# Router products in four column groups, top-2 by pairwise comparison and xs rows stored tile by tile

## What was changed

The router products go to four column groups: product k writes rows 32 (k mod 4) to 32 (k mod 4) + 19 of the bank, so that each group holds a sum over two of the eight k. The copy takes all 128 rows, the transposes are 128 wide, and a reduction adds the four groups while it reads the bank. `first_max` is gone: all 4 x 4 differences in each of the 20 sets of four (per token tile four expert sets and one group set) are compared with a table `beats`, and the count of those that beat an entry is its place; places 0 and 1 are the picks. ACT issues the store of a tile behind the activation of the next. Semaphores are merged in pairs (even_setup, odd_setup).

```diff
+            p_(pool.memset(beats[:, :], TIE))
+            for i in range(1, 4):
+                p_(pool.memset(beats[:, 4 * i:4 * i + i], -BELOW_TIE))
+            p_(pool.memset(beats[:, 0:16:5], BIG))
...
-                    ins = pe.matmul(bank(u)[0:20, :], rw[:, l, k, :], xT[:, k, :], start=(k == 0), stop=(k == KT - 1))
+                    ins = pe.matmul(bank(u)[32 * (k % 4):32 * (k % 4) + 20, :], rw[:, l, k, :], xT[:, k, :], start=(k < 4),
+                                    stop=(k >= 4), skip_group_check=True)
...
-                    ins = pe.transpose(bank(u)[:, 20 * t:20 * t + 20], lgT[:, t * P:(t + 1) * P], ident[0:20, 0:20])
+                    ins = pe.transpose(bank(u)[:, t * P:(t + 1) * P], lgT[:, t * P:(t + 1) * P], ident[:])
...
-                for t in range(TT):
-                    a_(act.activation(xn[:, t, :].rearrange("p (k a) -> p k a", k=KT),
-                                      h[:, t, :].rearrange("p (a k) -> p k a", k=KT), ACT.Copy,
-                                      scale=rstd[:, NORMS[f"ffn_norm{l}"], t:t + 1]), "xs_rows")
-                for t in range(TT):
-                    act.dma_start(xs[l][t * P:(t + 1) * P, :], xn[:, t, :]).then_inc(S["xs_stored"], 16)
+                for t in range(TT + 1):
+                    if t < TT:
+                        act.activation(xn[:, t, :].rearrange("p (k a) -> p k a", k=KT),
+                                       h[:, t, :].rearrange("p (a k) -> p k a", k=KT), ACT.Copy,
+                                       scale=rstd[:, NORMS[f"ffn_norm{l}"], t:t + 1]).then_inc(S["xs_rows"], 1)
+                    if t > 0:
+                        act.wait_ge(S["xs_rows"], TT * l + t)
+                        act.dma_start(xs[l][(t - 1) * P:t * P, :], xn[:, t - 1, :]).then_inc(S["xs_stored"], 16)
...
-                v(ts(rev4, iof[:, 0:4], -1.0, 4.0, ALU.mult, ALU.add))
...
-                evac(dve.tensor_copy(lgT, bank(u)[0:20, :]), u)
+                evac(dve.tensor_copy(lgT, bank(u)[:, :]), u)
...
-                evac(tt(lg20, bank(u)[:, 0:80].rearrange("p (t n) -> p t n", t=4),
-                        last(rstd[:, NORMS[f"ffn_norm{l}"], :], 20), ALU.mult), u)
+                parts = bank(u)[:, :].rearrange("p (t j n) -> p t n j", t=4, j=4)[:, :, 0:20, :]
+                evac(dve.tensor_reduce(lg20, parts, AX.X, ALU.add), u)
                 taken(dve, u)
+                v(tt(lg20, lg20, last(rstd[:, NORMS[f"ffn_norm{l}"], :], 20), ALU.mult))
                 v(tt(lg20, lg20, mid(rbias[:, l, :], 4), ALU.add))
-                first_max(lg, max1, eq5, best)
-                v(stt(second, best, -BIG, lg, ALU.mult, ALU.add))
-                first_max(second, max2, second, second)
...
-                v(tt(both, e16[0], e16[1], ALU.add))
-                tt(msum[:, :, :].rearrange("p t (g e) -> p t g e", g=4), both, in_group, ALU.mult).then_inc(S["msum_ready"], 1)
+                v(tt(beaten, lg_sets.unsqueeze(2).broadcast_to([P, 20, 4, 4]), last(lg_sets, 4), ALU.subtract))
+                v(tt(beaten_sets, beaten_sets, mid(beats[:, :], 20), ALU.is_ge))
+                v(dve.tensor_reduce(place_sets, beaten, AX.X, ALU.add))
+                v(ts(gf, place[:, :, 0, :], 0.0, None, ALU.is_equal))
+                in_group, e16 = last(gf, 4), place[:, :, 1:5, :]
+                stt(msum[:, :, :].rearrange("p t (g e) -> p t g e", g=4), e16, 2.0, in_group, ALU.is_lt, ALU.mult)\
+                    .then_inc(S["msum_ready"], 1)
...
-                v(tt(gsub, lg[:, :, 0, :], last(max1[:, :, 0], 4), ALU.subtract))
+                v(dve.tensor_reduce(top, lg[:, :, 0, :], AX.X, ALU.max))
+                v(tt(gsub, lg[:, :, 0, :], last(top, 4), ALU.subtract))
...
-                v(tt(gdif, max2[:, :, 1:5], max1[:, :, 1:5], ALU.subtract))
-                v(tt(gdif, gdif, gf, ALU.mult))
-                v(dve.tensor_reduce(dsub, gdif, AX.X, ALU.add))
+                v(tt(sel16, M12[1], M12[0], ALU.subtract))
+                sel_sets = sel16.rearrange("p t (g e) -> p t g e", g=4)
+                v(tt(sel_sets, sel_sets, lg[:, :, 1:5, :], ALU.mult))
+                v(dve.tensor_reduce(dsub, sel16, AX.X, ALU.add))
```

More of the change, by code:

```diff
@@ L33 @@
 BIG = 1.0e30
+TIE = 2.0 ** -125
+BELOW_TIE = 2.0 ** -125 * (1.0 - 2.0 ** -24)
 TWO_PI = 6.283185
@@ L143, in program @@
         spare = sb("spare", [P, 1])
+        beats = sb("beats", [P, 16])
         ssq = sb("ssq", [P, 7, 4])
@@ L506, in t4 @@
             return sm[:, lo:lo + 4 * k].rearrange("p (t k) -> p t k", t=4)
[L508 to L512, removed]
+        lg, place = [sm[:, 80 * n:80 * n + 80].rearrange("p (t g e) -> p t g e", t=4, g=5) for n in range(2)]
+        lg_sets, place_sets = [sm[:, 80 * n:80 * n + 80].rearrange("p (s e) -> p s e", e=4) for n in range(2)]
+        gf, top = t4(160, 4), sm[:, 512:516]
+        sel16, gsub, gexp, dsub, dexp, gs, gp, gmax = (
+            t4(240, 16), t4(80, 4), t4(96, 4), sm[:, 128:132], sm[:, 132:136], sm[:, 136:140],
             sm[:, 140:144], sm[:, 144:148])
@@ L515, in program @@
         M12 = [t4(320, 16), t4(384, 16)]
-        posf, rev4 = sm[:, 576:584], sm[:, 584:588]
+        posf = sm[:, 576:584]
         def c3(ap):
@@ L524, in program @@
                                            (240, NE), (256, NE), (272, 8), (280, 8))]
-        lgT = E4[0:20, 3072:3584]
+        lgT = E4[:, 3072:3584]
+        beaten = E4[:, 2048:2368].rearrange("p (s i j) -> p s i j", i=4, j=4)
+        beaten_sets = E4[:, 2048:2368].rearrange("p (s n) -> p s n", n=16)
         slot1h, item1h = v3(E4r, 8, 512, 512 + 8 * P), v3(E4r, 8, 1536, 1536 + 8 * NI)
@@ L936, in _ @@
             u = first["memKT"]
-            pe.wait_ge(S["memk_norm"], 1)
+            pe.wait_ge(S["even_setup"], 1)
             for k in range(0, KT, 2):
@@ L1026, in _ @@
             pe.wait_ge(S["ws_masked"], 1)
-            pe.wait_ge(S["vh_ready"], 1)
+            pe.wait_ge(S["even_setup"], 2)
             for n in range(H):
@@ L1326, in _ @@
             claim(pe, u)
-            pe.wait_ge(S["diag_rstd"], 1)
+            pe.wait_ge(S["odd_setup"], 1)
             for t in range(TT):
@@ L1333, in _ @@
             claim(pe, u)
-            pe.wait_ge(S["if_split"], 1)
+            pe.wait_ge(S["odd_setup"], 2)
             for k in range(KT):
@@ L2176, in _ @@
                 ins = ts(k, k, xrec[:, n:n + 1], None, ALU.mult)
-            ins.then_inc(S["memk_norm"], 1)
+            ins.then_inc(S["even_setup"], 1)
             copies("s5u", 0, 4, lambda n: uT[:, n, :])
@@ L2324, in attention @@
                 add_to_h(f"wo{l}")
[L2326 to L2332, removed]
             def experts(l):
@@ L2357, in experts @@
                 lg20 = sm[:, 0:80].rearrange("p (t n) -> p t n", t=4)
-                evac(tt(lg20, bank(u)[:, 0:80].rearrange("p (t n) -> p t n", t=4),
-                        last(rstd[:, NORMS[f"ffn_norm{l}"], :], 20), ALU.mult), u)
+                parts = bank(u)[:, :].rearrange("p (t j n) -> p t n j", t=4, j=4)[:, :, 0:20, :]
+                evac(dve.tensor_reduce(lg20, parts, AX.X, ALU.add), u)
                 taken(dve, u)
+                v(tt(lg20, lg20, last(rstd[:, NORMS[f"ffn_norm{l}"], :], 20), ALU.mult))
                 v(tt(lg20, lg20, mid(rbias[:, l, :], 4), ALU.add))
-                first_max(lg, max1, eq5, best)
-                v(stt(second, best, -BIG, lg, ALU.mult, ALU.add))
-                first_max(second, max2, second, second)
-                e16 = [b[:, :, 1:5, :] for b in (best, second)]
-                in_group = last(gf, 4)
-                both = M12[0].rearrange("p t (g e) -> p t g e", g=4)
-                v(tt(both, e16[0], e16[1], ALU.add))
-                tt(msum[:, :, :].rearrange("p t (g e) -> p t g e", g=4), both, in_group, ALU.mult).then_inc(S["msum_ready"], 1)
+                v(tt(beaten, lg_sets.unsqueeze(2).broadcast_to([P, 20, 4, 4]), last(lg_sets, 4), ALU.subtract))
[5 more added lines that the diff above has]
+                    .then_inc(S["msum_ready"], 1)
                 dve.wait_ge(S["msum_ready"], l + 1)
-                for mm, f in zip(M12, e16):
-                    v(tt(mm.rearrange("p t (g e) -> p t g e", g=4), f, in_group, ALU.mult))
+                for j in range(2):
+                    v(stt(M12[j].rearrange("p t (g e) -> p t g e", g=4), e16, float(j), in_group, ALU.is_equal, ALU.mult))
                 u = first[f"rank{l}"]
```

10 lines of the change are left out of this document (5 added, 5 removed).

## What the kernel has to compute

```python
grp_logits = (t @ w_grp + b_grp)
grp_p = softmax(grp_logits); grp = argmax(grp_logits)
exp_logits = (t @ w_exp + b_exp).reshape(-1, 4, 4)
sel = exp_logits[token, grp]
top_v, top_i = top_k(sel, 2)
w_tok = softmax(top_v) * grp_p[grp]
eid = grp * 4 + top_i
y = sum over both picks: w_tok * (silu(t @ w1[eid]) * (t @ w3[eid])) @ w2[eid]
```

## Where the time went without the edit

| | us |
|---|---|
| median of 3 runs | 1187.37 (1186.81 to 1187.86) |
| profiled execution, time | 1185.47 |
| profiled execution, span | 1183.7 |
| TensorE busy in the span | 1150.3 (97%) |
| DVE, ACT, POOL busy | 703.8, 620.7, 376.9 |

### Its profile

The page is one execution under the profiler, slowest core; times in us unless marked ns, Lnnn a source line. Parts: engine busy times, 40 slices in busy tenths (PEclk is TensorE's granted clock), DMA queues, the critical chain, the costliest instruction groups (busy, mean ns, idle before and its releaser), DMA issues.

```text
span 1183.7 us, 15597 instructions
## 1 busy us (share of the span) xinstructions
PE 1150.3 (97%) x5302; PEld 859.6 (73%) x5302; DVE 703.8 (59%) x1267; ACT 620.7 (52%) x1190; POOL 376.9 (32%) x342
## 2 busy tenths in 40 slices
PE   8899999999999899999999999999999998999998
PEld 5457875788778567777778887678887785677776
DVE  4797444322332688888645993682223326888886
ACT  2734256355643377777634354454465434677773
POOL 2024350564222021110636654253342230311113
PEclk9899999999999999999999999999999999999999
DMA  9542232278200899997732221022422009899968
GB/s 300 147 142 80 32 116 72 89 288 333 71 1 33 358 352 401 388 381 297 151 115 81 71 92 51 1 72 72 142 72 72 1 6 385 327 390 396 384 255 187
DMA packets 77644, 213.21 MB, mean 180 GB/s; under 512 B 24039, under 2 KB 24979, under 8 KB 65272
## 3 DMA queue, kind: packets, MB, share of 16 engines
q1 hardware_dynamic: 64688, 180.22, 41.0%
q0 software_dynamic: 10048, 27.20, 7.9%
q10 hardware_dynamic: 2840, 4.91, 1.1%
HBM read 187.90 MB, written 32.51 MB: 186 GB/s over the span
## 4 chain that ended last, share of the span: by engine, by line
PE 82%; DMA 5%; DVE 5%; ACT 4%; SPq 1%; issue 1%; ACTq 0%; POOL 0%; DVEq 0%; POOLq 0%
PE bank L856 39%; PE bank L1254 8%; PE bank L1225 8%; PE bank L1220 6%; DMA xs<-E 3%; PE bank L1079 2%; PE bank L1101 2%; PE bank L894 2%; PE bank L1277 2%; ACT E L1762 1%; PE bank L1040 1%; DMA h<-in_x 1%; PE bank L829 1%; DVE E2r L2487 1%; SPq L613 1%
## 5 line engine op out<-in xcount | busy, mean ns | idle before, releaser
L686 POOL TENSOR_TENSOR wlo<-W,whi 128x512 fp32r<-128x512 f32 x176 | 257.7, 1485 | 418.6 <-ACT whi L1484 418.1
L1484 ACT ACTIVATE whi<-W 128x512 fp32r<-128x512 f32 x176 | 108.3, 631 | 243.0 <-PE bank L856 226.0
L856 PE MATMUL bank<-whi,xTr 128*128 128x512 f32 x480 | 192.5, 401 | 1.2 <-ACT E L1974 0.6
L856 PE MATMUL bank<-wlo,xTr 128*128 128x512 f32 x416 | 162.1, 390 | 0.0
L856 PEld LDWEIGHTS bank<-whi,xTr 128*128 128x128 f32 x480 | 90.2, 188 | 21.9 <-POOL wlo L686 2.2
L856 PE MATMUL bank<-whi,E4r 128*128 128x512 f32 x256 | 99.8, 390 | 0.0
L1225 PE MATMUL bank<-E4r,E1r 128*128 128x512 f32 x360 | 98.8, 423 | 0.0
L856 PEld LDWEIGHTS bank<-wlo,xTr 128*128 128x128 f32 x416 | 78.2, 188 | 16.5 <-issue 1.2
L2076 DVE TENSOR_TENSOR h<-bank,h 128x512 f32<-128x512 f32 x32 | 21.8, 692 | 115.0 <-PE bank L856 115.0
L1225 PEld LDWEIGHTS bank<-E4r,E1r 128*128 128x128 f32 x360 | 67.6, 188 | 26.9 <-issue 13.4
L1254 PE MATMUL bank<-whi,E2r 128*128 128x512 f32 x240 | 82.7, 405 | 2.2 <-DVE E2r L2487 0.6
(11 more groups left out here) (506 smaller groups left out, 2497.1 us busy)
## 6 DMA issues: line engine op xcount, KB each, us to landing
E<-in_moe_w SPq DMA_DIRECT2D x48, 1024.0 KB, 15.3
W<-in_moe_w SPq DMA_DIRECT2D x32, 1024.0 KB, 10.9
xT<-in_moe_w SPq DMA_DIRECT2D x16, 1024.0 KB, 17.2
W<-in_od_w_in SPq DMA_DIRECT2D x7, 2048.0 KB, 8.4
ybuf<-E SPq DMA_DIRECT2D x26, 512.0 KB, 11.2
ybuf<-memV POOLq DMA_DIRECT2D x12, 1024.0 KB, 19.9
W<-in_w_mem_kv SPq DMA_DIRECT2D x4, 2048.0 KB, 9.8
W<-in_xa_wq SPq DMA_DIRECT2D x4, 2048.0 KB, 7.9
```

The costliest lines, as they stand in the source:

```text
L686: pool.tensor_tensor(wlo[s_ % RING][:, :], slot(name)[:, block_of(name, k), :], whi[s_ % RING][:, :].bitcast(F32), ALU.subtract).then_inc( ...
L856: ins = pe.matmul(bank(u + t)[:, :], a, b, start=(k == 0 and n == 0), stop=(k == KT - 1 and n == 2))
L1484: act.activation(whi[s_ % RING][:, :], slot(name)[:, block_of(name, k), :], ACT.Copy).then_inc(S["w_hi"], 1)
```

## Measured

The kernel now needs 0.5% less time.

The changed kernel takes 1182.0 us (median of 20 runs, 1177.8 to 1186.9), the kernel before 1187.85 (20 runs, 1184.7 to 1192.4): a ratio of 0.995 with a 95% interval of 0.9935 to 0.9964. The forecast was 1181.4. The profiled execution took 1182.34, its span is 1180.6.

The account below looks back on a forecast made before the run. Two paths ending nearly together at each expert stage's head, TensorE's compute and store plus gather, bound the kernel. Per layer 4.5 us earlier, less 1.5 for the clock, gives 6.0 over two layers: 1187.37 to 1181.4, range 1177.8 to 1185.2.

Parts of the forecast that it names:

- Router products, logits, top-2: Head of expert stage, layer 0: router products ready 4.6 us earlier, transposes +0.2, msum ready at 391.3, 5.4 earlier.
- rival of half an overlap: Router products: only neighbouring products' passes overlap, ready at 388.3, no clock fall, about 1178.6 us; chance 5%.
- The stall and TensorE's path: Behind rank products TensorE waits for the last xn activation, 394.1; line 1160 3.87 us earlier, gathered-row transposes reached at 413.22.
- The store and the gather: xs stores issued tile by tile: first lands at 396.75, last at 407.3, gather at 412.8, just ahead of TensorE.
- the 3.5 between one landing and the next: xs stores: each further store lands 3.5 us after the previous one, allowing for weights streaming beside them.
- the gather landing after 415: Sign, at the expert stage's first gather, that would show the forecast wrong; it expected the gather at 412.8.
- The 3.0 behind the 3.5: xs stores: 3.0 us each from the earlier landing spread over three further stores, raised to 3.5 for weight traffic.
- late stores: xs stores land at 411.0, gathered rows at 416.5: 1.2 us per layer, 1185.0; 10% together with ACT held up.
- The clock: TensorE idle around the rank products: a fall to 1.2 GHz likelier in each layer, costing about 1.5 us.
- rival of 1178.4: Clock stays up through TensorE's idle around the rank products: 2 x 4.5 = 9.0 us gained; chance 20%.
- The sum: Both expert stages: first gathered-row transposes 3.0 us earlier with a clock fall, 6.0 over two layers, giving 1181.4.
- What follows moves along: Behind the first gather: transposes, gathers and weight reloads shift with it, so two layers give 6.0 us.

Follow-up runs that it names:

- e12: Kernel before plus router column groups and tile-wise xs stores, keeping the old top-2 (second run of that kernel): 1182.05 us against 1187.06, ratio 0.9949.
- e5: Changed kernel with SP waiting for the four xs stores before the third item's up weights, six weight loads ahead: 1181.6 us against 1188.23, ratio 0.9936.
- each half alone: Router and top-2 with the old stores: 1187.26 us against 1187.17, ratio 1.0009; early stores alone on the kernel before: 1185.0 against 1187.17, ratio 0.9982.
- e3: Changed kernel with SP waiting for the four xs stores after five of the first nine weight loads: 1178.65 us against 1187.17, ratio 0.992.
- e1: Changed kernel with the four xs stores put back behind the last activation: 1187.26 us against 1187.17, ratio 1.0009.
- e2: Kernel before with only the xs stores moved to one tile at a time: 1185.0 us against 1187.17, ratio 0.9982.

## Afterwards

### Why the prediction was right, and the step that failed

**Router products, logits, top-2: right.** 4.38 for 4.6 and 5.10 for 5.4; the products were through by 386.81 (384.25 + 2.56) for 386.7. The 0.49 by the straight line between 80 and 512 elements was exact. The rival of half an overlap (ready at 388.3), which would follow from the strict order of matmuls that the Trainium skill states ("TensorE: Matmul & The Clock Gate", section "The mechanism"), is out by these rows. That the earlier msum is worth only what ACT allows was right as well, and e12 makes it sharper: the top-2 part brought nothing that could be told.

**The stall and TensorE's path: right.** The last activation ended at 394.1 as forecast; line 1170 started at 395.18 for 394.97; TensorE was at the turn at 413.08 for 413.22; and the issues on ACT cost nothing.

**The store and the gather: the step that failed.** "The first then lands at 396.75, the last at 407.3" and "the gather lands at 412.8, just ahead of TensorE". The first landing came as forecast, at 396.8. The term that failed is the 3.5 between one landing and the next: it measured 4.1, so the last store landed at 409.12, 1.8 late though inside the bounds of 403.3 to 411.0. The gather added 0.4 (from the last landing to the rows 5.89 instead of 5.52), and the rows came at 415.01, 1.9 behind TensorE instead of 0.4 ahead, and past the forecast's own sign of being wrong, "the gather landing after 415". The 3.0 behind the 3.5 was taken from a kernel whose four stores were issued at once; here they share the engines with the weights from the start, in the packet proportion shown at e5. In the numbers of the prediction it is its rival "late stores" at half its size.

**The clock: wrong in place, right in price.** The forecast had 1.5 us lost in each layer behind the wait for the activation, with a granted clock below 1.00 between 393 and 400 as its sign. In the change's two profiles none of four such waits lowered the clock, which by that sign speaks for the rival of 1178.4. It fell in layer 0 in both, behind the wait in front of the turn that the forecast didn't have, and cost 1.4 (turn to stage end 170.7 against 169.3 in the kernel before).

**The sum: right, in part by luck.** Forecast: 4.5 less 1.5 of clock, twice, 6.0. Found: TensorE 4.5 earlier in each layer, as forecast; less the wait for the gather and the fall, the stages end 1.3 and 3.4 earlier in the first profile (4.8), 1.9 and 3.6 in the second (5.5). Median against median it is 5.85 (1187.85 - 1182.0). But the first profile's own span fell by only 3.1, because the stretch between the stages took 394.2 for 392.6: the fall at 794. "What follows moves along" thus failed behind layer 0, here and, by half or more of the gain, in all eleven profiles with a shorter stage there.

That the medians gain more than these spans has to do with the profile before: it had few falls. Its granted clock was 0.9935 over the span, but 0.9918 in the mean of the 63 executions of that kernel whose clock is on record (those run beside the experiments), against 0.9907 in the change's 27. One less the clock, times the span, is an estimate of the work that an execution lost: 9.8 before, 11.0 with the change. With that taken off, the mean times are 1178.05 and 1170.93. By this estimate the change saved 7.1 where the forecast had 9.0, and lost 1.2 to the clock where it had 3.0. Both are wrong by nearly 2, and the errors cancel. The late gather is the part of the first error that rows show (waits of 1.97 and 1.18 in one profile, 1.39 and 1.09 in the other); where an average execution of either kernel loses its clock is not shown.

### What to carry to other kernels

When two paths end nearly together, shorten both or expect nothing: here each half alone gave a ratio whose interval holds 1. Price a transfer that you start earlier by the traffic it will meet at its new time, packet against packet, not by what it took before; and when you hold other traffic back for it, look for the transfer at the stage's far end that will pay. A shorter chain of small operations is worth nothing in front of a wait that another engine sets. And follow a gain past the end of its stage: in the profiles, all or most of layer 0's was gone before layer 1 began.

### What was not expected of the hardware

- The same gather of 512 KB took 4.1 to 4.6 us where the weights had run dry, and 8.4 and 8.8 where they were released just ahead of it (layer 0 of e5 and e3): nearly double.
- Four stores of 2 MB in all, their last issued at the same point, landed 15.0 us later beside the whole backlog of weights and 10.8 later with three loads fewer in it (e5).
- A wait of TensorE of 1.4 to 2.0 us in front of the turn lowered the clock in layer 0 of the change's two profiles and of e5, one of 4.5 in layer 0 of e1; in e1's layer 1, where it was 1.56, it didn't. One of 2.0 behind the rank products did so in two of twelve. Between the stages a wait of 2.24 to 2.31 left the clock at 2.4 GHz in the kernel before, e1 and e2, and one of 2.24 and 2.25 lowered it in the change's two profiles. What tells these places and layers apart was not tried.
